# DeltaNet: decay matrices from repeated row reads with a GpSimd select and one exponential, forward triangles turned on VectorE, and the output gate projection moved between the recurrence's steps

## The chip, the cores and the metric

The kernel runs on one core of one Trainium2 chip. The metric is device time in microseconds (us) of one execution; the number given for a kernel is the median of its runs. Engines are called PE (TensorE), ACT (ScalarE), DVE (VectorE), POOL (GpSimd) and SP (SyncE, which only issues transfers here).

## The reference, cut to what matters

One layer of a hybrid encoder: four branches fed from one projection of the normed input, a gated merge, cross-attention over a memory, and a mixture of experts. The change touches branch D, a bidirectional gated DeltaNet over 1024 positions, 4 heads of width 64 and chunks of 64 in the reference (the kernel takes tiles of 128 positions).

```
gam = jnp.cumsum(gc, axis=-1)
diff = gam[..., :, None] - gam[..., None, :]
decay = jnp.exp(jnp.where(incl, diff, -jnp.inf))
kk = jnp.einsum('bhntd,bhnsd->bhnts', kc, kc)
a_mat = jnp.where(strict, bc[..., None] * kk * decay, 0.0) + jnp.eye(c, dtype=jnp.float32)
sol = lax.linalg.triangular_solve(a_mat, rhs, left_side=True, lower=True, unit_diagonal=True)
qk = jnp.einsum('bhntd,bhnsd->bhnts', qc, kc) * decay
q_dec = qc * jnp.exp(gam)[..., None]
...
o = rmsnorm(o_f + o_b, norm_g) * jax.nn.silu(z.astype(f32)).reshape(B, S, GDN_HEADS, GDN_DV)
```

## The kernel before, in words

All matrix products with weights are made in fp16 pieces: a panel of weights (256 columns) lands in fp32, ACT makes its high half (L1358), DVE or POOL the low half (L1944, L2735), and PE forms three products per pair (L787). `plan_schedule` writes one list of steps that every engine walks in the same order, each engine doing its own share of a step. The dense products are cut into *parts* of six matmuls of 512 columns or twelve of 256; the function `dense` takes a list `between` of small steps, in which each `None` stands for one dense part. So the number of `None`s behind a step is how much dense filling PE does before the next small step. PE, ACT, DVE and POOL each run strictly in this order; a wait stops everything behind it on that engine. The dense results use two PSUM banks in turn.

DeltaNet runs between the dense parts of `nq`, `nk`, `nv`, the four `merge2` panels and two `early` panels, in three stages.

- **Decay loop**, `gdn_a`, tiles i = 0 to 7, forward and backward together (d = 0, 1; the backward direction takes tile 7 - i). Part 0: POOL multiplies a triangular mask by the log decays (L2793), PE turns this into segment sums with one fp32 matmul of 512 columns per direction (L979), ACT takes the exponential (L1707). Part 1: POOL masks it (L2799) into `NQT`, DVE scales a copy by beta into `NLT` (L2367), PE forms the key-key and query-key products (L989), and DVE multiplies these by the decay (L2375, marks `lt` and `qt`). Part 2: PE turns the forward `NLT` with four transposes (L996), and ACT copies the 32 by 32 diagonal blocks of both directions into `GDIAG`, eight copies a tile (L1715). `gdn_out` then stores the tile's 1 MB (`LQ`, two buffers used in turn) to DRAM from ACT's queue (L1747).
- **Inversion**, `gdn_inv`: after tiles 0 to 3 the collected blocks are stored and read back with one block per partition (`gdn_ship` L1751, `gdn_read` L1758); DVE inverts them row by row (L2385, L2388), turns and negates the result (L2391, L2393), ACT stores it (`gdn_back` L1763), and `gdn_load`, `gdn_load_inv` bring tiles back (L1774, L1782). Tiles 4 to 7 follow as a second batch.
- **Recurrence**, `gdn_c`, seven parts per tile: POOL spreads the small inverses (L2807) and copies log decays (L2820); PE forms decay exponents by one more product (L1014), ACT takes the exponential (L1725), and PE completes the inverse (L1023, L1033, L1040), the keys' transform (L1047), the new values and the state (L1053 to L1075). Each of parts 1 to 5 is followed by one dense part.

Then `nz`, the projection of the output gate (four groups, 16 parts), runs with `fin` (DeltaNet's norm) beside it, `fin_gate` multiplies by its silu, `early_in` reads four gates of the last merge back from DRAM, `fin_tr` turns the result on PE (L889), and the last merge follows.

## Time and profile before

| | |
|---|---|
| median of 3 runs | 2057.01 us (2053.49 to 2057.64) |
| profiled execution, own time | 2065.67 us |
| its span | 2063.9 us |
| busy: PE, DVE, ACT, POOL | 93%, 67%, 53%, 16% |
| mean granted TensorE clock | 0.971 of full |
| DeltaNet's decay loop, inversion and recurrence | about 674 to 955 us of the span |

Busy times are shares of the span; matmuls are pipelined and their ends are modelled. In the timeline a row's second number is the busy length of a merged run of equal instructions, and the start of the next row tells how long the run held its engine. A releaser in brackets is what ended an idle time. The landing time of a transfer counts from its issue.

### The profile page before, as it was taken

What the parts mean: (1) busy time and instruction counts of PE and PEld (TensorE: products, weight loads), DVE (VectorE), ACT (ScalarE), POOL (GpSimd) and SP (SyncE); (2) the same over time, 40 slices, a digit from 0 to 9 for tenths busy, and PEclk for the clock granted to TensorE, in tenths of its full rate; (3) what the DMA queues carried; (4) which work ended last, traced back from release to release, by engine and by line L of the source; (5) the groups of instructions that cost most, each with busy time, mean ns of one, the idle gap of its engine ahead of it and who ended that gap; (6) DMA issues with size and microseconds to landing.
All of it is one profiled execution on the core that took longest, in us unless ns stands there. A gap on an engine that the chain in (4) does not pass through costs nothing.

```text
span 2063.9 us, 33015 instructions
## 1 busy us (share of the span) xinstructions
PE 1909.5 (93%) x13076; PEld 1138.2 (55%) x13076; DVE 1388.5 (67%) x1831; ACT 1083.7 (53%) x1582; POOL 324.1 (16%) x285
## 2 busy tenths in 40 slices
PE   6999999999999999999999999895899999999991
PEld 3464565655544545767488855685355444444440
DVE  4555533799865687634643845437799999999986
ACT  4563223666656432223333534334588888888862
POOL 6000100344300523421000000000001111111102
PEclk9999999999999999999999999997899999999995
DMA  5411111212011352332321500403799999999976
GB/s 185 161 51 42 32 42 53 66 47 57 24 39 47 118 179 83 113 108 99 138 67 48 168 32 21 167 31 152 268 423 422 422 422 421 422 422 422 422 290 261
DMA packets 140522, 360.45 MB, mean 175 GB/s; under 512 B 38224, under 2 KB 91632, under 8 KB 113776
## 3 DMA queue, kind: packets, MB, share of 16 engines
q1 hardware_dynamic: 96608, 279.57, 35.7%
q10 hardware_dynamic: 34944, 46.14, 6.4%
q0 software_dynamic: 8848, 33.03, 4.1%
q8 instruction: 87, 1.43, 0.3%
q14 instruction: 35, 0.29, 0.0%
HBM read 307.85 MB, written 46.66 MB: 172 GB/s over the span
## 4 chain that ended last, share of the span: by engine, by line
PE 79%; DVE 9%; ACT 5%; issue 4%; DMA 1%; SPq 1%; DVEq 0%; ACTq 0%; POOL 0%; POOLq 0%
PE psum L787 40%; PE psum L1194 24%; ACT arena L1636 2%; PE psum L1183 1%; PE psum L1118 1%; PE psum L1093 1%; DVE arena L2288 1%; PE psum L917 1%; PE psum L1212 1%; PE psum L804 1%; PE psum L1053 1%; PE psum L989 1%; DMA arena<-in_w_in_dram 1%; PE psum L979 1%; PE psum L928 1%
## 5 line engine op out<-in xcount | busy, mean ns | idle before, releaser
L787 PE MATMUL psum<-arena 128*128 128x512 f16 (+2 forms) x6000 | 1016.6, 327 | 7.7 <-issue 2.8
L787 PEld LDWEIGHTS psum<-arena 128*128 128x128 f16 x6000 | 569.6, 98 | 391.5 <-issue 23.5
L1194 PE MATMUL psum<-arena 128*128 128x512 f16 x2304 | 513.5, 382 | 15.6 <-issue 12.5
L744 DVE SCALAR_TENSOR_TENSOR arena<-arena 128x2048 f16<-128x2048 f32 x192 | 437.6, 2286 | 57.9 <-ACT arena L738 57.6
L738 ACT ACTIVATE arena<-arena 128x2048 f16<-128x2048 f32 x192 | 365.5, 1908 | 69.6 <-DMA arena<-in_w_dram 42.9
L1194 PEld LDWEIGHTS psum<-arena 128*128 128x128 f16 x2304 | 224.7, 98 | 282.4 <-issue 24.7
L1944 DVE SCALAR_TENSOR_TENSOR arena<-arena 128x512 f16<-128x512 f32 (+1 forms) x185 | 124.9, 695 | 123.0 <-ACT arena L1358 122.6
L2847 POOL DMA_INDIRECT arena<-xhat,arena x32 | 67.5, 2109 | 842.1 <-PE psum L1183 446.0
L1358 ACT ACTIVATE arena<-arena 128x512 f16<-128x512 f32 (+1 forms) x212 | 127.0, 616 | 35.8 <-PE psum L787 11.4
L1379 ACT ACTIVATE arena<-psum,arena 128x512 f32<-128x512 f32 x64 | 43.8, 684 | 149.2 <-PE psum L787 149.1
L1443 ACT ACTIVATE arena<-psum 128x512 f32<-128x512 f32 (+3 forms) x51 | 29.9, 586 | 119.8 <-PE psum L787 119.8
L1407 ACT ACTIVATE arena<-arena 128x256 f32<-128x256 f32 x64 | 26.6, 416 | 108.9 <-DVE arena L1980 107.9
L2735 POOL TENSOR_SCALAR arena<-arena 128x512 f32<-128x512 f32 x27 | 57.5, 2129 | 138.8 <-ACT arena L1358 138.8
L2273 DVE CUSTOM_DVE_ANT_0 arena<-psum,arena 128x1024 f32<-128x1024 f32 x64 | 75.6, 1219 | 2.1 <-PE psum L904 2.0
L1968 DVE SCALAR_TENSOR_TENSOR arena<-arena,psum 128x512 f32<-128x512 f32 x64 | 43.8, 684 | 49.0 <-PE psum L787 34.8
L1636 ACT ACTIVATE arena<-arena 128x1024 f32<-128x1024 f32 x64 | 72.9, 1147 | 7.1 <-DVE arena L2273 7.0
L1998 DVE SCALAR_TENSOR_TENSOR arena<-psum,arena 128x512 f16<-128x512 f32 x36 | 24.8, 690 | 61.5 <-ACT arena L1443 31.0
L1980 DVE SCALAR_TENSOR_TENSOR arena<-psum,arena 128x512 f32<-128x512 f32 x32 | 22.1, 690 | 64.3 <-PE psum L787 64.3
L1645 ACT ACTIVATE arena<-psum 128x512 f16<-128x512 f32 x64 | 34.7, 595 | 55.1 <-PE psum L917 34.3
L2807 POOL TENSOR_TENSOR arena<-arena 128x512 f32<-128x512 f32 x32 | 34.8, 1106 | 128.0 <-DMA arena<-gdn_inv 82.6
L1859 ACT ACTIVATE arena<-psum 128x512 f32<-128x512 f32 x64 | 38.1, 597 | 14.2 <-PE psum L1194 13.9
L1183 PE MATMUL psum<-arena 128*128 128x128 f32 x256 | 34.4, 278 | 10.3 <-DMA arena<-xhat,arena 10.3
(390 smaller groups left out, 2089.6 us busy)
## 6 DMA issues: line engine op xcount, KB each, us to landing
arena<-in_w_dram SPq DMA_DIRECT2D x192, 1024.0 KB, 11.9
arena<-in_merge_w_dram SPq DMA_DIRECT2D x64, 256.0 KB, 3.0
yrows<-arena ACTq DMA_DIRECT2D x32, 512.0 KB, 7.9
arena<-in_w_in_dram SPq DMA_DIRECT2D x48, 256.0 KB, 2.8
gdn_lq<-arena ACTq DMA_DIRECT2D x8, 1024.0 KB, 4.0
arena<-gdn_lq ACTq DMA_DIRECT2D x8, 1024.0 KB, 5.1
arena<-in_xattn_wkv_dram SPq DMA_DIRECT2D x32, 256.0 KB, 2.8
yrows<-arena POOLq DMA_DIRECT2D x1, 7680.0 KB, 24.3
```

What stands on the lines that cost most here:

```text
L738: nc.scalar.activation(half_of(pieces(e, m)[0], half), half_of(XLAND[m], half), ACT.Copy, scale=WS).then_inc(w_hi[m], 1)
L744: nc.vector.scalar_tensor_tensor(half_of(lo, half), half_of(XLAND[m], half), WS, half_of(hi, half), ALU.mult, ALU.subtract).then_inc(w_lo[ ...
L787: mm = nc.tensor.matmul(bank[prt[0]:prt[1], c0:c1], lhs[a](k), rhs[b](k), start=(k == 0 and a + b == 0), stop=(k == nk - 1 and a == 1))
L1183: tr = nc.tensor.transpose(PS[:, k // 4, (k % 4) * P:(k % 4) * P + P], xs[:, k, :], ident)
L1194: mm = nc.tensor.matmul(PS[:, bank, :], left[a][:, k, :], right[b][:, k, columns], start=k + a + b == 0, stop=(k == n - 1 and a == 1))
L1358: S.activation(W[i % 2][0][:, 2 * j:2 * j + 2, 0:wide], LAND[c % NLAND][:, :, 0:wide], ACT.Copy, scale=WS).then_inc(*act_hi.mark(c))
L1379: S.activation(SG[gate_no[n] % 2], bank, ACT.Tanh, scale=0.5 / WS, bias=half_b[:, 8 * kind[1] + kind[2]:8 * kind[1] + kind[2] + 1]).then_i ...
L1636: S.activation(DS[u % 2][:, m, :], DS[u % 2][:, m, :], ACT.Exp, scale=-1.0, bias=d_mx[u % 2][:, m:m + 1], accum_out=d_l[u % 2][:, m:m + 1])\
L1944: V.scalar_tensor_tensor(W[i % 2][1][:, 2 * j:2 * j + 2, 0:wide], LAND[c % NLAND][:, :, 0:wide], WS, W[i % 2][0][:, 2 * j:2 * j + 2, 0:wid ...
L2273: V.tensor_tensor_reduce(out=DS[u % 2][:, m, :], in0=PS[:, 2 + 2 * m:4 + 2 * m, :].rearrange("p a b -> p (a b)"), in1=DWH[:, 896 - P * qt: ...
L2735: G.tensor_scalar(landed_c, landed_c, WS, None, ALU.mult).then_inc(*counter("pool_w_scaled").mark(chunk))
L2847: G.indirect_dma_start(XR[e % 2], None, XH_D, bass.IndirectOffsetOnAxis(IDX[:, e:e + 1], 0)).then_inc(rows_in[e % 2], 16)
```

## The change

It computes the decay without the masked matmul. The cumulative log decays `gam` (a product that exists already) are put in slot order, turned once on PE to 64 rows of 128, and stored to DRAM with their exponentials (`gdn_rows`). For each tile and direction ACT issues a read that repeats four of these rows on all 128 partitions (256 KB; `gdn_first` for tiles 0 and 1, then `gdn_a` part 0 two tiles ahead), POOL subtracts the partition's own `gam` and puts -10000 where the mask is zero (a select), and ACT takes one exponential straight into `NQT`. In the recurrence the exponentials are read from DRAM in the same way (four 64 KB reads a tile) instead of being formed by PE and ACT. The forward `NLT` is no longer transposed on PE: its blocks are copied as they are, the read-back comes as two transfers of 64 partitions, and DVE turns the forward half once per batch. `gdn_load_inv` becomes four transfers a tile instead of two. The 16 parts of `nz` move between the recurrence's steps, whose `None`s grow from five to seven a tile (more in the first three), while the decay loop has one fewer per tile; `NZT` gets another place. The first four gates of the last merge stay in SBUF and all stand ahead of their `up` products.

```diff
-    gdn += [("gdn_a", 0, 0), None, None]
+    gdn += [("gdn_a", 0, 0), None, None, None, None]
...
-        gdn += [("gdn_a", i, 2), ("gdn_out", i)] + [("gdn_ship", 0)] * (i == 3) + [None] * (1 + (i > 0))
+        gdn += [("gdn_a", i, 2), ("gdn_out", i)] + [("gdn_ship", 0)] * (i == 3) + [None]
...
-            gdn += [("gdn_c", i, part)] + [None] * (1 <= part < 6)
+            gdn += [("gdn_c", i, part)] + [None] * (1 + (i < 3 and part in (1, 4) and (i, part) != (2, 1)))
...
-    dense("nq", "nk", "nv", *merge(2), *[f"early{q}" for q in (1, 2)], between=gdn)
-    dense("nz", between=[("fin", "gdn")])
-    order += [("fin_gate", "gdn"), ("early_in",)]
+    dense("nq", "nk", "nv", *merge(2), *[f"early{q}" for q in (1, 2)], "nz", between=gdn)
...
# PE
+                elif what == "gdn_rows":
+                    pe.wait_ge(*counter("vec_gdnp").at("gam", 1))
+                    nc.tensor.transpose(PS[0:64, 6, 256:384], n_gas, ident).then_inc(*counter("pe_gdn").mark("rows"))
...
-                            pe.wait_ge(*po.at("tla", i, d))
-                            if i:
-                                pe.wait_ge(*a.at("dt", i - 1, d))
-                            nc.tensor.matmul(B0[:, :, :], st_f if d else st_b, NX[d], start=True, stop=True)\
-                                .then_inc(*q.mark("seg", i, d))
...
-                        elif d == 0:
-                            pe.wait_ge(*v.at("qt", i, 0))
-                            for h in range(NH):
-                                tr = nc.tensor.transpose(B1[:, h, :], NLT[s][0][:, h, :], ident)
-                            tr.then_inc(*q.mark("l0", i))
...
-                            pe.wait_ge(*po.at("lab", i, d))
-                            for t in range(2):
-                                mm = nc.tensor.matmul(B1[:, t, :], NWK[d][:, t, :], inc_b if d else inc_f, start=True, stop=True)
...
# ACT
-                            act.wait_ge(*q.at("seg", i, d))
-                            if i:
-                                act.wait_ge(*po.at("dts", i - 1, d))
-                            S.activation(NY[d], PS[:, 2 + 3 * d, :].rearrange("p (h n) -> p h n", h=NH), ACT.Exp)\
-                                .then_inc(*a.mark("dt", i, d))
+                            act.wait_ge(*po.at("low", i, d))
+                            after(act, lq_out[i % 2], 16 * (i // 2))
+                            S.activation(NQT[i % 2][d], NGR[i][d], ACT.Exp).then_inc(*a.mark("dt", i, d))
+                        j = i + 2
+                        for d in range(2):
+                            if j < TT:
+                                act.wait_ge(*(a.at("dt", j - 2, d) if j >= 4 else counter("act_gdnp").at("tm", "nv", 3)))
+                                r0 = 32 * d + 4 * (j if d == 0 else TT - 1 - j)
+                                S.dma_start(NGR[j][d], A["gdn_rows"][0, r0:r0 + 4].partition_broadcast(P)).then_inc(gam_in[j % 2], 16)
...
-                            act.wait_ge(*q.at("gbc", i, d))
...
-                            S.activation(NQD[d], PS[:, 3 + 3 * d, 0:256].rearrange("p (t n) -> p t n", t=2), ACT.Exp)\
-                                .then_inc(*a.mark("qd", i, d))
+                            for u in range(2):
+                                r0 = 32 * d + 4 * c + 2 * u
+                                S.dma_start(NQD[d][64 * u:64 * u + 64], A["gdn_rows"][1, r0:r0 + 2].partition_broadcast(64)).then_inc(eg_in, 16)
...
# DVE
-                        dve.wait_ge(diag_in[b], 16)
+                        dve.wait_ge(diag_in[b], 32)
+                        V.tensor_copy(U[0:64], UT[0:64].rearrange("p r c -> p c r")).then_inc(*v.mark("forward", b))
+                        dve.wait_ge(*v.last())
...
# POOL
-                            G.tensor_tensor(NX[d], over(inc_b if d else inc_f), bc(LAS[:, d, c_, :].unsqueeze(2), P, NH, P), ALU.mult)\
-                                .then_inc(*po.mark("tla", i, d))
...
-                            after(pool, lq_out[s], 16 * (i // 2))
-                            G.tensor_tensor(NQT[s][d], NY[d], over(inc_b if d else inc_f), ALU.mult).then_inc(*po.mark("dts", i, d))
+                            pool.wait_ge(gam_in[i % 2], 32 * (i // 2) + 32)
+                            G.tensor_tensor(NGR[i][d], NGR[i][d], bc(GAS[:, d, c_, :].unsqueeze(2), P, NH, P), ALU.subtract)\
+                                .then_inc(*po.mark("diff", i, d))
+                            pool.wait_ge(*po.last())
+                            G.affine_select(out=NGR[i][d], in_=NGR[i][d], compare_op=ALU.is_ge, fill=-10000.0, base=0,
+                                            pattern=[[0, NH], [-1 if d else 1, P]], channel_multiplier=1 if d else -1).then_inc(*po.mark("low", i, d))
```

ACT at the store of the decay loop's first tile, before: L1715 copies the diagonal blocks, L1747 stores the tile, L1707 is the exponential (here of tile 2), and the names in brackets are the semaphores waited for.

```order
L1715 ACTIVATE arena<-arena 32x128 [waits vec_gdn]
L1715 ACTIVATE arena<-arena 32x128 x3
L1747 DMA gdn_lq<-arena 128x2048 [waits vec_gdn]
L1707 ACTIVATE arena<-psum 128x512 [waits pool_gdn,pe_gdn] x2
L1715 ACTIVATE arena<-psum 32x128 [waits pe_gdn]
```

The same place in the change: L1728 are the copies, L1763 the store of tile 0, L1375 a gate's evacuation, L1716 the exponential of tile 2, L1722 the two reads of rows for tile 4; the last row stores tile 1.

```order
L1763 DMA gdn_lq<-arena 128x2048 [waits vec_gdn]
L1375 ACTIVATE arena<-psum,arena 128x512 [waits vec_evac,pe_mm]
L1716 ACTIVATE arena<-arena 128x512 [waits gdn_lq_out0,pool_gdn] x2
L1722 DMA arena<-gdn_rows 128x512 [waits act_gdn] x2
L1728 ACTIVATE arena<-arena 32x128 [waits vec_gdn,pe_mm]
L1728 ACTIVATE arena<-arena 32x128 x3
L1728 ACTIVATE arena<-arena 32x128 [waits vec_gdn]
L1728 ACTIVATE arena<-arena 32x128 x3
L1763 DMA gdn_lq<-arena 128x2048 [waits vec_gdn]
```

The wait for the store's completion (`gdn_lq_out0`), which POOL had one step later, now stands on ACT, ahead of the exponential of the tile after next and of the next tile's copies and store.

PE in the decay loop, tiles 1 and 2, before (L989 the key products, L979 segment sums, L996 transposes, L787 dense filling):

```order
L989 MATMUL psum<-arena 128x128 x16
L787 MATMUL psum<-arena 128x512 x6
L979 MATMUL psum<-arena 128x512 x2
L787 MATMUL psum<-arena 128x512 x6
L996 MATMUL psum<-arena 128x128 x4
L787 MATMUL psum<-arena 128x512 x12
L989 MATMUL psum<-arena 128x128 x16
```

and in the change (L991 the key products, L794 the filling):

```order
L991 MATMUL psum<-arena 128x128 x16
L794 MATMUL psum<-arena 128x512 x18
L991 MATMUL psum<-arena 128x128 x16
L794 MATMUL psum<-arena 128x512 x18
L991 MATMUL psum<-arena 128x128 x16
```

Segment sums and transposes are gone and four parts of filling have become three. From the first key products to the first matmul of the recurrence 52 parts stand now, and 59 before; in the recurrence 61 parts stand now (16 of them `nz`), and 40 before, with `nz` behind it.

## Rows read from the trace of the kernel before

**Rows 1.** Windows: decay loop: busy PE, weight loads, DVE, ACT, POOL, clock, DMA.

```profile
660.00:760.00 100.00, 95.92 (x606) 52.58 (x605) 73.17 (x113) 48.00 (x108) 40.06 (x32) 0.98 0.37 125
```

**Rows 2.** Waits of PE, 640 to 1010 us: total, times, longest.

```profile
PE psum L1033 <- DVE arena L2406: 4.4, 8, 1.5
PE psum L996 <- DVE arena L2375: 3.1, 1, 3.1
PE psum L1047 <- ACT arena L1735: 2.3, 2, 1.4
PE psum L1014 <- DVE arena L2432: 1.9, 4, 0.6
```

**Rows 3.** Timeline of PE, decay loop and start of the recurrence: start, busy length, instructions.

```profile
681.78 1.88 PE L979 MATMUL psum<-arena 128*128 128x512 f32 x4
683.50 1.46 PE L787 MATMUL psum<-arena 128*128 128x512 f16 x6
684.79 0.60 PE L996 MATMUL psum<-arena 128*128 128x128 f32 x4
685.23 1.46 PE L787 MATMUL psum<-arena 128*128 128x512 f16 x6
...
792.34 0.61 PE L1014 MATMUL psum<-arena 128*128 128x128 f32 x4
792.88 0.44 PE L1023 MATMUL psum<-arena 32*32 32x32 f32 x16
```

**Rows 4.** Groups of ACT, 670 to 760 us: count, busy us, mean ns, idle before.

```profile
L1715 ACT ACTIVATE arena<-arena 32x128 f32<-32x128 f32 x32 | 9.8, 307 | 0.8
L1707 ACT ACTIVATE arena<-psum 128x512 f32<-128x512 f32 x16 | 9.6, 597 | 13.3 <-PE psum L979 10.3 <-PE psum L787 3.0
```

**Rows 5.** Transfers: KB each, us to landing; two of 700 to 760 us, one of all.

```profile
gdn_lq<-arena ACTq DMA_DIRECT2D x6, 1024.0 KB, 4.2
...
arena<-gdn_diag ACTq DMA_DIRECT2D x1, 512.0 KB, 7.2
...
arena<-in_gains_dram ACTq DMA_DIRECT2D x4, 512.0 KB, 3.3
```

**Rows 6.** Groups of POOL by form.

```profile
L2807 POOL TENSOR_TENSOR arena<-arena 128x512 f32<-128x512 f32 x32 | 34.8, 1106 | 128.0 <-DMA arena<-gdn_inv 82.6 <-PE psum L1061 45.4
...
L2696 POOL TENSOR_SCALAR_AFFINE_SELECT arena<-arena 128x128 f32<-128x128 f32 x5 | 1.3, 283 | 0.2 <-POOL arena L2704 0.2
```

**Rows 7.** Timeline of ACT and its queue: stores of tiles 0 and 4, loads of inverses.

```profile
686.38 0.34 ACTq L1747 DMA_DIRECT2D gdn_lq<-arena  x1
...
722.94 0.34 ACTq L1747 DMA_DIRECT2D gdn_lq<-arena  x1
...
783.33 2.63 ACTq L1782 DMA_DIRECT2D arena<-gdn_inv  x4
```

**Rows 8.** Timeline of DVE: first instruction, turn and last instruction of the inversion.

```profile
733.77 1.02 DVE L2385 TENSOR_TENSOR arena<-arena 128x30 f32<-128x30 f32 x1
...
775.54 1.06 DVE L2391 TENSOR_SCALAR arena<-arena 128x1024 f32<-128x1024 f32 x1
...
777.49 0.09 DVE L2396 MEMSET arena<- 128x32 f32 x1
```

**Rows 9.** Transfers of 770 to 800 us: KB each, us to landing.

```profile
gdn_inv<-arena ACTq DMA_DIRECT2D x2, 512.0 KB, 3.1
```

**Rows 10.** Timeline of PE: end of the recurrence, wait ahead of `fin_tr`.

```profile
954.70 26.30 PE L787 MATMUL psum<-arena 128*128 128x256 f16 x216
982.05 1.97 PE L889 MATMUL psum<-arena 128*128 128x128 f32 x16 [1.05 <-DVE arena L2235]
```

**Rows 11.** Landing of all 16 transfers of `gdn_lq`, stores and loads.

```profile
DMA to landing us min/median/max: 3.8/4.8/8.0
```

**Rows 12.** Windows of PE after its idle stretch: length, busy, granted clock, DMA.

```profile
754.00:755.00 1.00, 1.00 (x5) 0.50 0.00 0
...
757.00:758.00 1.00, 1.00 (x6) 0.89 1.09 451
```

More of the change, by code:

```diff
@@ L467, in build @@
         NKE, NKD, NWK, NQD, NVN = ([f32(UN + 5120 + 1280 * d + 256 * j, 2, P) for d in range(2)] for j in range(5))
+        NGR = [[f32(BR + 8192 + 1024 * j + 512 * d, NH, P) for d in range(2)] if j < 2 else (NX, NZ_)[j % 2] for j in range(TT)]
         GDIAG = [f32(UN + 5120 + 1024 * b, 32, 32) for b in range(2)]
@@ L476, in build @@
         NSQ = f32(UN + 4104, 2, T)
-        NZT = f32(UN, TT, 256)
+        NZT = f32(BR + 2048, TT, 256)
         NTMP = f32(UN + 2048, TT, 256)
@@ L646, in build @@
         g_of = {k: n for n, k in enumerate(kind_of)}
-        gates = [n for n, k in enumerate(kind_of) if k[0] == "gate"]
+        kept = [n for n, k in enumerate(kind_of) if k[0] == "gate" and k[1] == 3 and k[2] < EARLY[0]]
+        gates = [n for n, k in enumerate(kind_of) if k[0] == "gate" and n not in kept]
         adds = [n for n, k in enumerate(kind_of) if k[0] == "up" and k[1] != 1]
@@ L677, in build @@
         lq_in = [sem(f"gdn_lq_in{s}") for s in range(2)]
+        rows_out = sem("gdn_rows_out")
+        gam_in = [sem(f"gdn_gam_in{s}") for s in range(2)]
+        eg_in = sem("gdn_eg_in")
         diag_out = [sem(f"gdn_diag_out{b}") for b in range(2)]
```

113 lines of the change are left out of this document (64 added, 49 removed).

## Prediction

> **What bounds the kernel now.** I read first the windows by engine, then the waits of PE, then the timelines of the single steps, and last the transfers. In the decay loop PE is busy for 95.9 of 100 us while DVE, ACT and POOL are busy for 73, 48 and 40 [rows 1]; so each matmul removed there is worth its length, as long as nothing else takes over. The waits of PE over DeltaNet's stages are small: 4.4 us for L1033, 3.1 for L996 (one stretch), 2.3 for L1047 and 1.9 for L1014 [rows 2]. The timelines give the price of what goes: the four segment sums hold PE from 681.78 to 683.50, 1.72 us; a dense part of six matmuls from 683.50 to 684.79, 1.29; the four transposes from 684.79 to 685.23, 0.44; the decay-exponent products 0.54 per direction, from 792.34 to 792.88 [rows 3]. The inversion on DVE is a serial stretch of 43.8 us, from 733.77 to 777.58 [rows 8], and the recurrence stands behind it.
>
> **The change, part by part.** The sum is made against the profiled execution, 2065.67 us (span 2063.9); the median shown is 2057.01, 8.7 lower, and I carry the difference over to the median.
>
> PE loses 8 segment sums (13.8 us), 8 sets of transposes (3.5) and 16 products of decay exponents (16 x 0.54 = 8.6): 25.9 us [rows 3]. It gains one transpose for the rows, 0.11 (a quarter of the four). If PE alone counted, the kernel would gain these 25.8 us. But the decay loop gets a new bound.
>
> **The decay loop on ACT.** The exponential of tile i+2 now writes into the buffer that the store of tile i reads, so ACT waits for the store to land. Behind this wait stand, on the same engine, the row reads, the copies and the store of tile i+1. So from store to store the period is: landing 4.2 [rows 5], two exponentials 1.2 (0.597 each), eight copies 2.5 (307 ns each) [rows 4], two issues 0.7 (0.34 as for the store) [rows 7] and some 0.1 between: 8.7 us. PE needs only 5.7 in it: 1.8 for the 16 key products (an estimate, four times the 0.44 of four transposes of the same tile) and three parts of 1.29. POOL needs 2 x 1.11 for the subtraction and 2 x 1.13 for the select (four times the 283 ns of 128x128), 4.5 [rows 6]; both are hidden. Before, the first store stood at 686.38 and the fifth at 722.94, 36.6 apart, 9.1 a tile [rows 7]. After: the first comes earlier by the segment sums and transposes that PE no longer does ahead of it, 2.2, so at 684.2; four periods and one gate evacuation (0.6) later the fifth stands at 719.6. So PE's four removed steps return only 1.1 of their 8.6 us up to there, and PE waits for the evacuations that stand behind ACT's wait.
>
> **The inversion.** The read of the collected blocks follows the fifth store by its issue and one conversion (0.34 + 0.6) and takes 7.2 [rows 5], plus 0.3 for its being two transfers: the inversion starts at 728.0, not at 733.77. It takes 43.8, and the new turn 1.1, as the existing turn of 128x1024 does [rows 8]; below this, half of it or nothing is possible, since DVE turns only 64 partitions. End: 772.9. Storing it costs 0.4 and 3.1 to land [rows 9]; then ACT issues eight loads of inverses and two reads at 0.66 each (2.63 for four [rows 7]), 6.6, where it had four loads and one read. One conversion, one gate evacuation (0.6 each, the size of the exponential) and two dense parts (2.6) later PE reaches the recurrence: 786.8 instead of 792.88 [rows 3]. **-6.1.** If the loads were hidden it would be -8.7; if the eight loads held DMA too, up to 4 less.
>
> **The recurrence.** It loses 8.6 of products and the 1.9 of L1014's wait [rows 2]. It holds 61 parts to the end of `nz` where 40 in it and 16 behind it stood (16 x 256-column groups run at the dense rate at 954.70 [rows 10]): 5 more parts that had stood ahead, +6.5. ACT issues four reads of exponentials instead of two exponentials, and four loads of inverses instead of two, 0.66 each; L1047's wait for an ACT copy, 2.3 [rows 2], I take to double, +2.3; the bounds are 0 and 9.2 (two more issues, 1.3, in each of seven tiles). **-1.7.**
>
> **The end.** `fin_tr` waits 1.05 for DVE behind `nz` [rows 10]. After the change eleven parts of gates, 14 us, lie there as filling, and the wait goes: **-1.1.** The four gates that stay in SBUF save a read that is hidden already; the storing of the rows and the first reads stand under dense parts; if that cover fails, the first tile's rows are late by one store and one read, up to 8 us (3.1 and 4.2 with the issues), once.
>
> Sum: -6.1 - 1.7 - 1.1 = -8.9; 2056.8 for the profiled execution, **2048.1** for the median.
>
> A rule bears on the period. The Trainium skill, "DMA: Bandwidth & Descriptors", section "Queues, rings and completion order", says that SP and ACT each own one ring on every DMA engine, and that each DMA engine consumes descriptors in ring order. By it the store stands behind the two row reads on ACT's queue. Reads of 512 KB took 3.3 us [rows 5], and they are issued 2.6 us (the copies) before the store: it would land 0.7 later in each of four periods, and the sum would be -6.1, 2050.9. No row of before has reads and a store queued together so, and I leave it out.
>
> **The rivals.**
> *PE alone counts.* If the store lands early enough, or ACT's order leaves slack that I don't see, and the inversion is then earlier too, PE's 25.8 us show: 2057.0 - 25.8 = 2031. For it: PE at 95.9% and the small waits. Against it: the landing of 4.2 stands on ACT's chain whatever PE does. With the period at PE's need plus a fourth part, 7.0, it would be -8.9 - 6.8, so 2041.
>
> *Nothing is gained.* The recurrence takes back what its start gains: L1047's wait at its bound 9.2 instead of 2.3 gives -2.0, about 2055; with the loads of inverses late as well, 2057. For it: ACT's queue is the one that everything was added to.
>
> *Slower: the stores land late.* Of 16 transfers of `gdn_lq` the median landing is 4.8 and the slowest 8.0 [rows 11]. The loop's gain over before is 9.1 - 8.7 = 0.4 a tile, so each further microsecond of landing costs four by the fifth store. At 8.0 the period is 12.5, the fifth store 15.2 later, and the read queued behind it waits 3.8 longer: -8.9 + 19.0 = +10.1, 2067. It decides against the change from a landing of 6.0 (4.2 + 8.9 / 5, four periods and the read). For it: the row reads share ACT's queue with the store; against it: the stores alone have 4.2.
>
> *Slower: the clock.* After its one idle stretch of 3.1 us [rows 2] PE runs at a granted clock of 0.50, its 1.2 GHz level, and is back at 0.89 only three windows later [rows 12]. In the loop PE would now wait 3.0 us (8.7 - 5.7) in every period. If each wait brought the lower level for a whole pass, PE would need 11.4 instead of 8.7 in each of the eight passes: the five up to the read alone give 5 x 2.7 = 13.5, +4.6, 2061.6. Against it: at half speed for 3.9 us PE loses 2 us, needs 7.7, and is still inside 8.7. The Trainium skill, "TensorE: Matmul & The Clock Gate", section "HAM oscillation — how this bites in real kernels", describes this as a wait for a transfer that recurs in each pass of a loop and lets the clock fall each time.
>
> **How the numbers follow.** My forecast, 2048, has 0.50, with a range of its own of 2041 to 2055 (bounds of the loads, of the turn and of L1047). PE alone counting, wholly or partly, has 0.20; nothing gained 0.10; late stores 0.13; the clock 0.07. The range 2028 to 2061 leaves out the worst of the late stores, most of the clock and little below 2031. A measurement can tell 0.2%, 4.1 us, from no change. Faster than 2052.9 are 0.48 of the forecast, the 0.20, and 0.02 of the late stores that are only a little late: 0.70. Within 4.1 us lie 0.02 of the forecast, 0.08 of nothing gained, 0.01 of the late stores and 0.04 of the clock: 0.15. Slower are the other 0.02, 0.10 and 0.03: 0.15.
>
> **What would show it.** In the profile after, stores of the decay loop (L1763) some 8.7 us apart, with the exponential (L1716) idle before it on the landing of `gdn_lq`, and PE's dense matmuls waiting for ACT in the same stretch; the inversion's first instruction near 728 and the recurrence's first product near 787; L1047's wait for ACT grown; `fin_tr` without its wait. I am wrong if the exponential waits for POOL or not at all (then nearer 2031), if the landing is over 6 us, if the windows of the decay loop show a clock near 0.50 in every period, or if the recurrence's stretch grows by more than its five parts.

## The result, and the profile after

The change takes 2031.89 us (median of 4 runs, 2028.88 to 2035.83) against 2056.77 us beside it (4 runs): a ratio of 0.989, with an interval of 0.9877 to 0.9903, 24.9 us faster. The forecast was 2048.1 us, 8.9 us faster. The sign and the range held, the size did not: the gain is almost three times as large, and it is near that of the rival "PE alone counts".

The page of the kernel after begins so (busy time of each engine, its share of the span, instructions):

```profile
span 2027.1 us, 32760 instructions
PE 1878.2 (93%) x12949; PEld 1117.6 (55%) x12949; DVE 1384.4 (68%) x1833; ACT 1078.0 (53%) x1568; POOL 308.8 (15%) x269
```

The two profiled executions are 36.8 us apart in their spans, more than the medians: that of before is longer than each of its four runs, that of after is the shortest of its runs. So I compare stretches. Marks of PE, kernel before (each row: line, count, ns of one, first and last start in the span): L953 is the last work ahead of DeltaNet's loop, L1023 the recurrence's first product, L1075 its last line, L1093 the first product of the cross-attention.

```profile
L953 PE MATMUL psum<-arena x32: 272/273/273, 656.4 to 671.5; 128*128 128x128 f32 x32
L1023 PE MATMUL psum<-arena x384: 191/191/363, 792.9 to 941.0; 32*32 32x32 f32 x128, 64*64 64x64 f32 x64
L1075 PE MATMUL psum<-arena x128: 222/275/275, 809.9 to 954.6; 128*128 128x64 f32 x128
L1093 PE MATMUL psum<-arena x192: 272/273/283, 1203.2 to 1307.8; 128*128 128x256 f16 x192
```

The same marks of the kernel after, under their new lines:

```profile
L960 PE MATMUL psum<-arena x32: 272/272/273, 654.2 to 669.2; 128*128 128x128 f32 x32
L1015 PE MATMUL psum<-arena x384: 191/191/267, 779.0 to 937.1; 32*32 32x32 f32 x128, 64*64 64x64 f32 x64
L1066 PE MATMUL psum<-arena x128: 222/275/275, 797.5 to 950.7; 128*128 128x64 f32 x128
L1084 PE MATMUL psum<-arena x192: 272/273/283, 1176.5 to 1281.1; 128*128 128x256 f16 x192
```

| stretch | before | after | change | forecast |
|---|---|---|---|---|
| end of preparation (L953, L960) to the recurrence | 121.4 | 109.8 | -11.6 | -6.1 |
| recurrence to cross-attention | 410.3 | 397.5 | -12.8 | -2.8 (-1.7 and -1.1) |
| sum | 531.7 | 507.3 | -24.4 | -8.9 |

The sum is near the difference of the medians; of the remaining 12.4 us between the spans 2.3 lie ahead of these stretches and 10.1 behind them, in stages that the change hardly touches. Each stretch is one execution: the change once more (e11_again below) takes 399.1 from the recurrence to the cross-attention, so a difference of under 2 us there says little.

**The decay loop.** ACT of the kernel after, where [rows 7] showed the stores of before (start, busy us, instructions, idle time before and what ended it; L1763 stores a tile, L1716 is the exponential):

```profile
682.55 0.33 ACTq L1763 DMA_DIRECT2D gdn_lq<-arena  x1
...
686.48 1.15 ACT L1716 ACTIVATE arena<-arena 128x512 f32<-128x512 f32 x2 [0.42 <-DMA gdn_lq<-arena]
...
693.73 1.15 ACT L1716 ACTIVATE arena<-arena 128x512 f32<-128x512 f32 x2 [2.36 <-DMA gdn_lq<-arena]
...
697.40 0.33 ACTq L1763 DMA_DIRECT2D gdn_lq<-arena  x1
697.47 0.64 ACT L1728 ACTIVATE arena<-arena 32x128 f32<-32x128 f32 x2
...
713.36 0.33 ACTq L1763 DMA_DIRECT2D gdn_lq<-arena  x1
```

The wait that the prediction named is there, 15.0 us in six exponentials. From the first to the fifth store it is 30.8 us, 7.7 a tile, where I had worked out 8.7 and where before took 9.1. The row at 697.47 tells why I was too high: in the order of the program the eight copies stand ahead of the store, but the trace shows two to four of them behind its issue, while it lands, and I had added all eight to the landing. The stores land in 4.5 us by the median of eight, against 4.0 for the same eight before, and the slowest takes 5.9, far from the 8.0 of [rows 11]; the rival of the late stores fell.

**The inversion.** In [rows 8] it took 43.8 us. DVE of the kernel after: its work just ahead (the first two rows), the first instructions of the inversion (L2402 is the new turn) and its last:

```profile
715.67 0.69 DVE L1965 SCALAR_TENSOR_TENSOR arena<-arena 128x512 f16<-128x512 f32 x1 [2.41 <-ACT arena L1349]
...
716.99 1.34 DVE L1994 TENSOR_TENSOR arena<-arena 128x512 f32<-128x512 f32 x1
...
723.43 1.06 DVE L2402 COPY arena<-arena 64x1024 f32<-64x1024 f32 x1
724.53 0.20 DVE L2407 TENSOR_TENSOR arena<-arena 128x30 f32<-128x30 f32 x1
724.77 0.21 DVE L2410 TENSOR_TENSOR arena<-arena 128x30 f32<-128x30 f32 x1
...
763.82 0.09 DVE L2418 MEMSET arena<- 128x32 f32 x1
```

With the turn it is 40.5 us. The turn costs the 1.06 forecast, on 64 partitions as long as the old turn on 128, yet the whole is 3.3 us shorter, not 1.1 longer. The first instruction is the same as at 733.77 in [rows 8], of 128x30: 0.20 us here, 1.02 there. Four instructions of before were slow in this way; the others of them, and POOL's instructions of the same time, in the kernel before:

```profile
734.82 0.98 DVE L2388 TENSOR_TENSOR arena<-arena 128x30 f32<-128x30 f32 x1
...
741.55 1.38 DVE L2385 TENSOR_TENSOR arena<-arena 128x130 f32<-128x130 f32 x1
742.97 1.25 DVE L2388 TENSOR_TENSOR arena<-arena 128x130 f32<-128x130 f32 x1
```

```profile
733.24 2.50 POOL L2793 TENSOR_TENSOR arena<-arena 128x512 f32<-128x512 f32 x2
741.51 2.54 POOL L2799 TENSOR_TENSOR arena<-arena 128x512 f32<-128x512 f32 x2 [5.78 <-ACT arena L1707]
```

They lie exactly beside POOL's multiplications. Alone, later in the same inversion or in the change, instructions of these sizes take 0.19 to 0.30, so the four account for 3.6 us; of the rest, 0.6 is a weight conversion that no longer lies inside the inversion and 0.2 a short wait. In the change POOL does its work a step earlier and is idle during the first inversion. DVE's work ahead of it runs beside POOL instead and is slowed there: the 1.34 of the second row above, 1.11 and 0.98 behind it, where 0.69 is usual.

**Waits of PE** from 640 to 1010 us, which answer to [rows 2] (total, times, longest):

```profile
PE psum L794 <- DVE arena L1988: 6.1, 1, 6.1
PE psum L1038 <- ACT arena L1751: 5.2, 3, 2.2
PE psum L794 <- ACT arena L1375: 4.9, 2, 2.6
PE psum L991 <- DVE arena L2395: 3.6, 4, 1.3
...
PE psum L1024 <- DVE arena L2428: 1.0, 1, 1.0
```

L1038 is L1047 of before: its wait grew from 2.3 to 5.2, near the doubling that I took. L1024 is L1033: 4.4 became 1.0. The first, third and fourth row lie ahead of the recurrence and are nearly all of PE's idle time there. Most of it, 9.7 of 14.6, is for DVE: 6.1 in one wait at 739 to 745, for an evacuation (L1988) that stands behind DVE's inversion rows and a tile's products, and 3.6 for products. For ACT it is 4.9, and only the 2.6 at 712 are an evacuation behind the wait for the store; 2.35 lie behind the inversion. In the windows the stretches read as follows (length, busy PE, weight loads, DVE, ACT, POOL, granted clock, DMA). Kernel before, up to the recurrence, the recurrence, and from there to the cross-attention:

```profile
671.50:792.90 121.40, 117.32 (x701) 61.45 (x699) 86.19 (x151) 46.61 (x110) 44.30 (x36) 0.99 0.46 150
792.90:954.60 161.70, 151.79 (x1773) 112.58 (x1773) 91.35 (x242) 39.08 (x91) 55.69 (x77) 0.99 0.28 84
954.60:1203.20 248.60, 245.03 (x1839) 181.45 (x1839) 129.69 (x178) 100.17 (x203) 0.72 (x6) 0.99 0.32 107
```

Kernel after:

```profile
669.30:779.00 109.70, 95.01 (x602) 49.50 (x600) 84.00 (x149) 46.64 (x109) 36.12 (x38) 0.97 0.63 196
779.00:950.70 171.70, 165.55 (x1922) 121.63 (x1922) 92.51 (x252) 38.23 (x84) 49.38 (x59) 1.00 0.34 99
950.70:1176.50 225.80, 223.32 (x1659) 163.25 (x1659) 126.34 (x173) 95.48 (x195) 0.72 (x6) 1.00 0.34 114
```

Ahead of the recurrence PE lost 22.3 us of work and gained 10.6 of idle time. In the recurrence, with 21 dense parts more in it, PE's idle time fell from 9.9 to 6.2 us, and the granted clock, which fell once there before (at 897, to 0.50) and once behind, did not fall in either stretch. Such a fall mostly costs some 1.7 us in lost cycles (one minus the granted clock, summed over windows of 1 us).

### The profile page after: what moved, and what is told of

It reads as the page before. It is cut to its first block, busy times and chain, and to the rows that moved or that the text cites. A ratio compares the mean times of both kernels' runs of the same rounds, so it can differ in the third digit from the quotient of the medians.

```text
span 2027.1 us, 32760 instructions
## 1 busy us (share of the span) xinstructions
PE 1878.2 (93%) x12949; PEld 1117.6 (55%) x12949; DVE 1384.4 (68%) x1833; ACT 1078.0 (53%) x1568; POOL 308.8 (15%) x269
## 4 chain that ended last, share of the span: by engine, by line
PE 77%; DVE 10%; ACT 5%; issue 4%; DMA 2%; ACTq 1%; SPq 1%; DVEq 0%; POOLq 0%
PE psum L794 39%; PE psum L1185 24%; ACT arena L1631 2%; PE psum L1174 1%; PE psum L1109 1%; PE psum L1084 1%; DVE arena L2308 1%; PE psum L924 1%; PE psum L1203 1%; PE psum L811 1%; DMA gdn_lq<-arena 1%; PE psum L1066 1%; PE psum L1044 1%; DMA arena<-in_w_in_dram 1%; PE psum L935 1%
## 5 line engine op out<-in xcount | busy, mean ns | idle before, releaser
L794 PE MATMUL psum<-arena 128*128 128x512 f16 (+2 forms) x6000 | 1013.4, 326 | 17.6 <-ACT arena L1375 6.8
L794 PEld LDWEIGHTS psum<-arena 128*128 128x128 f16 x6000 | 567.6, 98 | 398.6 <-issue 15.6
L1185 PE MATMUL psum<-arena 128*128 128x512 f16 x2304 | 512.3, 381 | 14.7 <-issue 11.7
L1375 ACT ACTIVATE arena<-psum,arena 128x512 f32<-128x512 f32 x60 | 41.0, 684 | 140.3 <-PE psum L794 139.6
L1988 DVE SCALAR_TENSOR_TENSOR arena<-arena,psum 128x512 f32<-128x512 f32 x64 | 43.8, 684 | 42.7 <-PE psum L794 31.9
L1880 ACT ACTIVATE arena<-psum 128x512 f32<-128x512 f32 x64 | 38.2, 597 | 13.9 <-PE psum L1185 13.1
```

Of the source, the lines that this page charges most:

```text
L794: mm = nc.tensor.matmul(bank[prt[0]:prt[1], c0:c1], lhs[a](k), rhs[b](k), start=(k == 0 and a + b == 0), stop=(k == nk - 1 and a == 1))
L1185: mm = nc.tensor.matmul(PS[:, bank, :], left[a][:, k, :], right[b][:, k, columns], start=k + a + b == 0, stop=(k == n - 1 and a == 1))
L1988: V.scalar_tensor_tensor(dst, gate, 1.0, bank, ALU.add, ALU.mult).then_inc(*e.mark(n))
```

## The experiments

Theory after the result: ahead of the recurrence the change is held by a chain over the stores, DVE's inversion and the loads, and most of PE's removed work is lost in it; the rest of the gain is made in the recurrence, by row reads and filling together. In the tables "start" is from the first key products to the recurrence's first product, "recurrence" from there to its last product, "behind" from there to the cross-attention's first product. Before: 114.4, 161.7, 248.6. After: 103.1, 171.7, 225.8. Each stretch is of one execution: a fall of the clock behind the recurrence, which the kernel after lacks and e11_again, the same kernel, has, makes 225.8 into 227.3. Ratios are to the kernel before on the same chip, with their intervals.

| run | median us | ratio | start | recurrence | behind |
|---|---|---|---|---|---|
| e1_own | 2041.99 | 0.9934 (0.9915 to 0.9953) | 112.4 | 173.5 | 225.8 |
| e5_own2 | 2032.17 | 0.9889 (0.9869 to 0.9909) | 101.4 | 174.0 | 225.9 |
| e7_peback | 2043.41 | 0.9941 (0.9924 to 0.9958) | 106.7 | 174.8 | 227.5 |
| e3_pool | 2038.41 | 0.9915 (0.9894 to 0.9937) | 107.7 | 174.2 | 225.8 |
| e4_bype | 2046.55 | 0.9950 (0.9932 to 0.9969) | 103.2 | 183.3 | 227.5 |
| e2_behind | 2060.05 | 1.0021 (1.0007 to 1.0034) | 103.4 | 170.6 | 251.9 |
| e6_warm | 2054.63 | 0.9996 (0.9981 to 1.0011) | 103.3 | 169.0 | 253.5 |
| e8_spq | 2037.65 | 0.9912 (0.9893 to 0.9930) | 107.7 | 174.3 | 227.3 |
| e11_again | 2033.01 | 0.9872 (0.9854 to 0.9890) | 102.8 | 171.8 | 227.3 |
| e9_reorder | 2032.93 | 0.9871 (0.9854 to 0.9889) | 101.0 | 173.4 | 227.5 |
| e10_both | 2030.78 | 0.9859 (0.9842 to 0.9877) | 99.5 | 174.8 | 227.5 |

### The store's landing: e1_own and e5_own2

```diff
-                            after(act, lq_out[i % 2], 16 * (i // 2))
-                            S.activation(NQT[i % 2][d], NGR[i][d], ACT.Exp).then_inc(*a.mark("dt", i, d))
+                            act.wait_ge(*(v.at("qt", i - 1, d) if i else counter("act_gdnp").at("tm", "nv", 3)))
+                            S.activation(NY[d], NGR[i][d], ACT.Exp).then_inc(*a.mark("dt", i, d))
...
+                            after(dve, lq_out[s], 16 * (i // 2))
+                            V.tensor_tensor(NLT[s][d], NY[d], bc(BES[:, d, c, :].unsqueeze(2), P, NH, P), ALU.mult)
```

> The exponential writes into a tile of its own and VectorE, not ScalarE, waits for the store of two tiles ago. Theory (the decay loop is held by the store's landing, ScalarE idles 2.3 to 3.7 us a tile on it): the stores come 6.5 to 7.2 us apart instead of 7.7, ScalarE's waits on gdn_lq are gone, the recurrence starts 3 to 6 us earlier and the kernel takes 2026 to 2029. Rival (the inversion on VectorE sets the start of the recurrence and has no slack to the loop): the stores come closer, but the start stays within 1 us, 2031 to 2033. Second rival (POOL's subtraction and select move beside the inversion and slow it): start later by 2 to 4, 2034 to 2036.

It came out slower than every answer that I had written down. ACT's waits in the stretch up to the recurrence:

```profile
ACT arena L1716 <- DVE arena L2397: 32.9, 12, 5.4
```

The edit took 15.0 us of waiting for the store away and put 32.9 us of waiting for DVE in its place, since the tile is free only when DVE has formed both products of the tile before. So it doesn't price the store's landing, but it shows what a later exponential costs: the start came 9.3 us later. In e5_own2 two such tiles are used in turn (`NY`, and the space of the small inverses, which is free in the loop), and the wait is for the tile two before.

> As the run with an exponential tile of its own, but with two of these tiles in turn, so that the exponential waits for neither the store nor the products of the tile just before. Theory (ScalarE's order, with the exponential late in it, holds the decay loop): the stores come 6.5 to 7.2 us apart instead of 7.7, from the first key products to the recurrence 97 to 100 us instead of 103.1, kernel 2026 to 2029. Rival (the inversion and the loads behind it set the start): 102 to 104 us, 2031 to 2033.

ACT has no wait for `gdn_lq` any more, the first and fifth store are 29.3 us apart (682.92 and 712.18), 7.3 a tile instead of 7.7, and the recurrence starts 1.7 us earlier. The time is 2032.17, as with the wait, against 2026 to 2029 expected; the recurrence is 2.3 longer, 1.7 of it one fall of the clock. So the store's landing was a real bound of the loop, but a cheap one, and the rival, that the rest of the chain holds the start, is nearer to the truth. ACT's waits in the loop are now for DVE: 22.5 us for the products that the copies read, 12.4 in the change.

### PE's removed work in the loop: e7_peback

```diff
+                        if part == 0:
...
+                            for h in range(4 if d else 6):
+                                nc.tensor.matmul(B0[:, h % 4, :], st_b, inc_f, start=True, stop=True)
```

> Ten products of constants a tile, as long as the segment sums and transposes that the change removed (some 2.2 us a tile, 17 to 18 us in all), are put back on PE in the decay loop; nothing waits for them. Theory (the loop is held by the store's landing and ScalarE's order, PE has slack in it): from the first key products to the recurrence 105 to 110 us instead of 103.1, kernel 2034 to 2038. Rival (PE is the bound there and its removed work is what the change gained): 115 to 121 us, 2044 to 2050.

The added work, from the first key products to the recurrence (group of PE by line: count, busy us, mean ns), and the mark of the recurrence:

```profile
L987 PE MATMUL psum<-arena 128*128 128x128 f32 x140 | 16.8, 275 | 0.0
```

```profile
L1021 PE MATMUL psum<-arena x384: 191/191/267, 784.8 to 945.9; 32*32 32x32 f32 x128, 64*64 64x64 f32 x64
```

Of 16.8 us put back, the start grew by 3.6. The products for tile 0, 20 more such instructions, stand ahead of the first key products: from the end of the preparation (669.2 in both) the recurrence is 5.8 later, for some 19 us in all. By the stretch this speaks for the theory: PE has slack in the loop, and what it no longer does there is worth about three tenths of its length. The kernel took 2043, 11.5 more than the change, between the ranges of theory (2034 to 2038) and rival (2044 to 2050). Of the 14.1 us between the two profiled spans 5.8 are the start, 3.1 the recurrence and 1.7 the stretch behind it, each of the two with one fall of the clock, and 3.5 lie behind the cross-attention's first product.

### POOL beside the inversion: e3_pool

```diff
+                    if b == 0 and first_row == 1:
+                        pool.wait_ge(*counter("vec_gdn").at("forward", 0))
+                        for k in range(4):
+                            G.tensor_tensor(XZD, over(inc_b), bc(GAS[:, 0, k, :].unsqueeze(2), P, NH, P), ALU.mult).then_inc(*po.mark("extra", k))
+                            pool.wait_ge(*po.last())
```

> Four POOL multiplications of 128x512 are added, started with the first batch's inversion; nothing uses their result. Theory (before, the inversion was 4.4 us longer because four of its instructions ran beside POOL's four multiplications and took 1.0 to 1.4 us each instead of 0.2 to 0.3): VectorE's first instructions take 0.6 to 1.3 us, the inversion grows by 3 to 5 us, the recurrence starts as much later, kernel 2035 to 2037. Rival (they were slow for another reason, or the inversion doesn't set the start): instructions of 0.2 us, or start within 1 us, 2031 to 2033.

POOL and, below it, DVE at the start of the inversion (L2410 and L2413 are L2407 and L2410 of the change):

```profile
725.61 4.40 POOL L2827 TENSOR_TENSOR arena<-arena 128x512 f32<-128x512 f32 x4 [11.82 <-DVE arena L2405]
```

```profile
725.56 0.21 DVE L2410 TENSOR_TENSOR arena<-arena 128x30 f32<-128x30 f32 x1
725.80 0.92 DVE L2413 TENSOR_TENSOR arena<-arena 128x30 f32<-128x30 f32 x1
726.75 1.09 DVE L2410 TENSOR_TENSOR arena<-arena 128x58 f32<-128x58 f32 x1
...
731.27 0.69 DVE L1991 SCALAR_TENSOR_TENSOR arena<-arena,psum 128x512 f32<-128x512 f32 x1
731.99 1.48 DVE L1997 TENSOR_TENSOR arena<-arena 128x512 f32<-128x512 f32 x1
...
770.24 0.09 DVE L2421 MEMSET arena<- 128x32 f32 x1
```

The instruction that begins just ahead of POOL takes 0.21; the next, of the same size, takes 0.92 beside it and 0.21 in the change. The inversion takes 45.8 us, from 724.50 to the last row's end, 5.3 more than in the change. The start grew by 4.6 us and the time by 6.5. The four extra multiplications also delay POOL's own work for the last tile, so the 5.3 are not all theirs. But the rival, that the inversion has slack, is out: what slows DVE there shows at the start nearly in full. L1991, which reads one operand from PSUM, keeps its 0.69 and L1997 with both from SBUF takes 1.48.

The Trainium skill, "GPSIMD Engine Reference", section "Specifications", says that GpSimd's interfaces to SBUF are shared with VectorE, with contention for VectorE instructions that have two SBUF inputs. These rows agree, with 0.92 to 1.48 us beside POOL against 0.21 and 0.69.

### Row reads and filling, one at a time: e4_bype, e2_behind, e6_warm

e4_bype forms the recurrence's exponentials on POOL, PE and ACT as before, with the new filling:

```diff
+                            pe.wait_ge(*po.at("lab", i, d))
+                            for t in range(2):
+                                mm = nc.tensor.matmul(B1[:, t, :], NWK[d][:, t, :], inc_b if d else inc_f, start=True, stop=True)
...
-                                S.dma_start(NQD[d][64 * u:64 * u + 64], A["gdn_rows"][1, r0:r0 + 2].partition_broadcast(64)).then_inc(eg_in, 16)
+                            S.activation(NQD[d], PS[:, 3 + 3 * d, 0:256].rearrange("p (t n) -> p t n", t=2), ACT.Exp)
```

> In the recurrence the exponentials are formed by POOL, PE and ScalarE as before; all else as in the change. Theory (each product costs PE 0.54 us and a wait): 16 products give 8.6 us of PE, less 2 to 3 us that the four reads a tile cost in waits for ScalarE: recurrence 5 to 7 us longer, kernel 2037 to 2039. Rival (ScalarE's queue with its nine issues a tile costs as much as the products did): 2031 to 2033.

e2_behind keeps the reads and takes the old filling:

```diff
-            gdn += [("gdn_c", i, part)] + [None] * (1 + (i < 3 and part in (1, 4) and (i, part) != (2, 1)))
+            gdn += [("gdn_c", i, part)] + [None] * (1 <= part < 6)
...
-    dense("nq", "nk", "nv", *merge(2), *[f"early{q}" for q in (1, 2)], "nz", between=gdn)
+    dense("nq", "nk", "nv", *merge(2), *[f"early{q}" for q in (1, 2)], between=gdn)
+    dense("nz")
```

> The recurrence gets back its old filling (one dense part behind parts 1 to 5 of a tile) and the 16 parts of the output gate projection stand behind it. PE's work is the same. Theory (the recurrence gained 9.9 us, 8.2 more than forecast, because a dense part behind every step hides PE's waits for the small steps): from the recurrence's first product to the end of the projection 5 to 9 us longer, PE's waits of L1024 and at part 0 back, kernel 2037 to 2041. Rival (the gain came from the row reads that replace the products): 2031 to 2034, no longer stretch.

Both cost more than expected, the second far more: 2060, where 2037 to 2041 was expected, and no faster than the kernel before. The change and these two start the recurrence after the same 103.1 to 103.4, so the rest can be compared. From the recurrence to the cross-attention, with the reads or the products, and with the old or the new filling (before has five dense parts less in this stretch; 6.5 us, at 1.29 each as in [rows 3], are added to its 410.3):

| | old filling | new filling |
|---|---|---|
| products on PE | 416.8 (before, with 6.5) | 410.8 (e4_bype) |
| row reads | 422.5 (e2_behind) | 397.5 (after), 399.1 (e11_again) |

So the filling alone is worth 6.0, the reads alone lose 5.7, both together gain 17.7 to 19.3. Only the kernel before lacks the rest of the change (loads of inverses in four transfers, kept gates, the moved `fin` steps), so that rest is in both single numbers and no run has it alone; free of it are the steps from e2_behind and e4_bype to the change, 23.4 to 25.0 for the filling where reads are and 11.7 to 13.3 for the reads where the filling is. e2_behind's execution, 2054.8, is also the shortest of its twelve. The windows of the recurrence show it; first e4_bype, then e2_behind:

```profile
782.60:965.90 183.30, 177.28 (x1982) 132.08 (x1982) 94.79 (x251) 44.61 (x101) 56.11 (x76) 0.99 0.27 81
```

```profile
780.80:951.40 170.60, 155.52 (x1713) 110.12 (x1713) 91.28 (x247) 33.04 (x75) 49.30 (x59) 0.92 0.31 91
```

With products and new filling PE is full, and the products stretch the recurrence by 11.6 us (183.3 against 171.7; one fall of the clock, some 1.7 us, is in it). With reads and old filling PE has 21 parts, 27 us, less to do in it than after the change, and is only 1.1 us faster: it idles for 15.1 us, and its mean clock is 0.92. Windows of 1 us just behind part 0 of a tile, in e2_behind:

```profile
872.00:873.00 1.00, 0.96 (x45) 0.79 (x36) 0.87 (x4) 0.00 (x0) 0.23 (x1) 0.81 0.45 120
873.00:874.00 1.00, 1.00 (x3) 0.35 (x4) 0.94 (x4) 0.00 (x0) 0.00 (x0) 0.50 0.52 92
```

The granted clock falls to 0.50, the 1.2 GHz level, in eight places of the recurrence, about one a tile; in that of the kernel after there is none, in before one. Seven follow parts 6 and 0, small products with nothing dense between them, and one (at 859) a wait of 2.3 us for a copy of ACT. The decay-exponent products had stood between parts 6 and 0. e6_warm tests this: e2_behind with two products of constants per direction there, whose results nothing reads.

```diff
+                            for t in range(2):
+                                nc.tensor.matmul(B1[:, t, :], st_b, inc_f, start=True, stop=True)
```

> The run with the old filling (2060.05 us), with two products of constants per direction and tile added on PE where the decay-exponent products stood; nothing uses them. Theory (without them PE idles enough at parts 0 and 6 of each tile that the granted clock falls to 0.5 once a tile, eight dips of some 1.7 us in lost cycles): the dips go, the recurrence takes 162 to 168 us instead of 170.6 although PE has 8 to 9 us more to do, kernel 2050 to 2057. Rival (the old filling loses through waits for ScalarE and transfers alone): dips stay or their going gives nothing, 170 to 179 us, 2060 to 2068.

```profile
780.20:949.20 169.00, 156.44 (x1772) 116.20 (x1772) 91.22 (x247) 32.98 (x75) 48.95 (x58) 0.96 0.32 92
```

With some 8.6 us more to do (16 times the 0.54 of [rows 3]) the recurrence is 1.6 us shorter; three falls of the clock are left of eight, and the mean is 0.96. PE's time adds up: against the kernel before, e2_behind's recurrence has 8.2 us less work, 12.0 more in lost cycles and 5.2 more idle time, 8.9 longer in all; e6_warm has 7.8 more work than e2_behind, 6.8 less in lost cycles and 2.5 less idle time. So the clock is the larger part of what the reads lost under the old filling, by this account, and e6_warm confirms about half of it. The expectation was that all falls go and the recurrence takes 162 to 168. Behind the recurrence e6_warm's execution has a fall of the clock of its own, so that from the recurrence to the cross-attention both take 422.5; its median, 5.4 less than e2_behind's, is that of the kernel before, no better. What else idles PE in e2_behind are waits for DVE (9.9 us) and ACT (4.4), which I have not taken apart.

### ACT's queue: e8_spq, e9_reorder, e10_both, e11_again

e8_spq lets SyncE issue the loads of inverses and of the stored tiles from tile 2 on:

```diff
+                elif step[0] == "gdn_load_inv":
+                    i = step[1]
+                    s = i % 2
+                    sp.wait_ge(inv_out[i // 4], 32)
...
-                            S.dma_start(XZC[s][:, 8 * n + 4 * d:8 * n + 4 * d + 4, :],
```

> The loads of inverses and, from tile 2 on, of the stored tiles are issued by SyncE instead of ScalarE. Theory (ScalarE's issues make PE wait for its copies, 5.2 us at L1038 in the recurrence and 2.4 ahead of it): these waits fall below 2 us in all, the recurrence takes 166 to 169 us instead of 171.7 and starts 1 to 2.4 earlier, kernel 2026 to 2029. Rival (they are hidden, PE has its filling): 2031 to 2033. Second rival (SyncE's weight panels come late behind its new waits): 2034 or more, with waits on the panels' conversion.

The second rival came true. Waits of PE and, below, of ACT in the loop and the recurrence:

```profile
PE psum L794 <- ACT arena L1391: 8.3, 3, 4.9
```

```profile
ACT arena L1365 <- DMA arena<-in_merge_w_dram: 10.7, 1, 10.7
```

L1365 makes the high half of a weight panel: it waited 10.7 us for a panel whose load stood behind SyncE's new waits. L1038's wait is gone, as meant, but PE waits 4.5 for ACT at a later product, the clock falls once, and the recurrence is 2.6 longer.

e9_reorder leaves the loads on ACT and moves them; e10_both adds the two exponential tiles; e11_again is the change, unaltered, beside them.

```diff
-    gdn += [("gdn_back", 0)] + [None] * 6 + [("gdn_load_inv", 0), ("gdn_load_inv", 1), ("gdn_read", 1)] + [None] * 7
+    gdn += [("gdn_back", 0), ("gdn_read", 1)] + [None] * 6 + [("gdn_load_inv", 0)] + [None] * 7
...
-            if part == 2 and i and i + 1 < TT:
+            if part == 2 * (i == 3) and i and i + 1 < TT:
...
+            if (i, part) == (0, 1):
+                gdn += [("gdn_load_inv", 1)]
```

> The changed kernel once more, unaltered, beside the two below. Both theories: 2031 to 2034; from the first key products to the recurrence 102 to 104 us, the recurrence 171 to 175 (with none or one fall of the granted clock in it).

> ScalarE's issues are moved: the second read of blocks right behind the write-back, the loads of tile 1's inverses behind part 1 of tile 0, the loads for the next tile behind part 0 instead of part 2 (tile 3 as it was). Theory (ScalarE's issues stand ahead of a gate evacuation before the recurrence, 2.4 us of PE, and ahead of the copies that L1038 waits for, 5.2 us): recurrence 1.5 to 2.5 us earlier, its waits on ScalarE below 2 us, kernel 2026 to 2029. Rival (the small inverses on POOL or the filling take their place): within 1 us of the unaltered kernel.

> The reordering and the two exponential tiles together. Theory (the two gains are of different places and add up, 1.7 us ahead of the recurrence and that of the reordering): 2 to 4 us less than the unaltered kernel by the stretches of the profile, 2025 to 2029. Rival (the inversion on VectorE holds the start whatever is ahead of it): no more than the reordering alone.

The start moves as expected: 102.8, 101.0, 99.5. The gain ends there: the recurrence is longer by as much (171.8, 173.4, 174.8), and start and recurrence together are 274.6, 274.4 and 274.3 in the three. The medians, 2033.01, 2032.93 and 2030.78, can't be told apart, where at most 2029 was expected of the last two. In e9_reorder L1038 waits 2.0 instead of 5.1, but PE now waits for POOL at the recurrence's first product and for ACT at another line, 2 us each; in e10_both the clock falls once in the recurrence, about 1.7 us in lost cycles. Whether these are all that holds the end in its place is open. No version tried beats the change clearly.

## Why the prediction was wrong in size

**What bounds the kernel now: half right.** That the decay loop gets a new bound, the exponential behind the store's landing on ACT, is in the trace as forecast, and e7_peback shows the consequence: PE's removed work there is worth three tenths of its length. What PE then waits for is not as forecast: 9.7 us for DVE and 4.9 for ACT, of which 2.6 stand behind the wait for the store.

**The period: mechanism right, size off.** The sum of landing (4.2), two exponentials (1.2) and eight copies (2.5) adds what partly overlaps, copies and landing; it measured 7.7, not 8.7. The price of the wait, by e5_own2, is 1.7 us at the start.

**The inversion: the step that failed first.** I wrote "It takes 43.8, and the new turn 1.1": 44.9, and it measured 40.5. I carried a duration over without asking what made it so long, though its first row in [rows 8], 1.02 us for 30 elements, was odd. Before, four of its instructions ran beside POOL's multiplications, which is 3.6 of the 4.4. Counted from the end of the preparation, the inversion started 2.3 us earlier than forecast (723.43 to 669.3, against 728.0 to 671.5), was 4.4 shorter with its turn, and the chain behind it took 1.2 more: these make up the 5.5 us by which -11.6 differs from -6.1. The start did not follow the read of the blocks, as I had it: the fifth store came some 4 us earlier than forecast, but DVE, busy without a gap from 715.67 to 723.43, reached the turn behind its own work and waited for no transfer. The chain behind it in the kernel after:

```profile
764.29 4.28 DMA gdn_inv<-arena
768.65 0.38 ACTq L1803
...
775.68 0.57 ACT arena L1375
776.30 2.76 PE psum L794 x12
```

This is the write-back, the issues of ten transfers and the evacuation that I had put together, 15.1 us from the inversion's end to the recurrence instead of 13.9; the write-back's landing, 4.28 where I had 3.1, is the difference.

**The recurrence: the step that failed most.** The sum was -8.6 for products, -1.9 for L1014's wait, +6.5 for five parts, +2.3 for L1047. The terms that e4_bype and the waits can price are near: products and their waits 11.6, of which 1.7 is a fall of the clock, against 10.5, and L1047 +2.9; the five parts have no run of their own. What is missing is a term. I counted filling as work and nothing else. The windows of before had the price, which I did not take: PE idle for 9.9 of 161.7 us, of which L1033's 4.4 [rows 2] I quoted and then did not use, and a fall of the clock. From the recurrence to the cross-attention PE's time changed by -4.5 in work, -3.4 in lost cycles (one fall in the recurrence and one behind it, both gone) and -4.9 in idle time, where the sum had -2.1, nothing and -0.7: 2.4, 3.4 and 4.2 make up the 10 us by which -12.8 differs from -2.8. The idle time is the filling's, 6.2 us where 9.9 stood. The lost cycles are in part chance: e11_again, the same kernel, has a fall behind the recurrence too, and seven of the nine other runs with the new filling have one in the recurrence. In this stretch the gain holds only with both halves of the change: each alone, with the rest of the change, came within 6 us of nothing, one on either side.

**The end: right.** `fin_tr` stands directly behind the filling, without the 1.05 of [rows 10].

**The rivals.** "PE alone counts" gives the right number, 2031, by the wrong way: PE's idle time ahead of the recurrence grew by 10.6 us. The rule of queue order, by which I had estimated 0.7 us more of landing, may be in the 0.5 by which it grew, 4.5 against 4.0 over the eight stores of each kernel (the 4.2 of [rows 5] are six of them); no run took the reads away to tell, and the period was shorter than either sum. Of the clock as a rival I looked at the wrong stage. In the loop it falls twice, and costs 3.4 us in lost cycles in all. In the recurrence, with the reads and without the filling, it falls about once a tile, and the kernel is then no faster than before (e2_behind, 1.0021).

The Trainium skill, "TensorE: Matmul & The Clock Gate", section "HAM oscillation — how this bites in real kernels", describes a clock that falls in every pass of a loop because of its waits. e2_behind's recurrence shows that, eight falls and a mean of 0.92; its waits are mostly for other engines, not for a transfer.

## What to carry to other kernels

Before a measured stretch is carried over, look whether its rows are all of normal length: a DVE instruction of 30 elements that takes 1.02 us says that something runs beside it, and the change may move that away. Work that moves into a latency-bound chain is worth what the chain's idle time and clock cost there, so read PE's idle time and granted clock of that stage before and price the filling by it. Work removed from such a chain can cost more than it saves until something takes its place, as in e2_behind; so two edits that belong together are to be priced together.

## What was not expected of the hardware

Small products that nobody needed did not make the recurrence longer: with 8.6 us of them e6_warm's took 169.0 us where e2_behind's took 170.6, with three falls of the clock in place of eight; the executions differ by a fall elsewhere too, so the 1.6 is not to be relied on. And most of DVE's instructions with two operands in SBUF were slowed beside POOL, the small ones most: 0.92 for 30 elements (0.21 alone), 1.09 for 58 (0.22 alone), 1.48 for 512 (0.69 alone). They were not slowed alike: one of 512 that begins at the seam of two POOL multiplications (733.05 in the kernel before) took 0.79.
